# Expert feed-forward in 11 tiles of 256 columns, 1 KB load rows and pieces of 2048

## The chip, the cores and the metric

The kernel runs on one core of one Trainium2 chip, as one program with its instructions written out for each engine: TensorE (matrix products), VectorE, ScalarE, GpSimd and SyncE, which issues the loads. The metric is the device time of one execution in microseconds (us), lower is better. Before the change the median of three runs is 1602.17 us (1600.12 to 1602.78).

## The reference

Two layers over 256 tokens of width 1024, all in float32. Layer 0 is an RWKV-7 time mix beside attention over 256 memory tokens, then a dense gated feed-forward. Layer 1 is a stick-breaking attention beside memory attention, then a mixture of 8 experts, of which each token uses two. The change touches the experts alone:

```python
def swiglu(x, w_gate_up, w_down):
    gate, up = jnp.split(x @ w_gate_up, 2, axis=-1)
    return (jax.nn.silu(gate) * up) @ w_down

logits = _f32(x @ w_router)
top_logits, top_idx = lax.top_k(logits, TOP_K)
top_w = jax.nn.softmax(top_logits, axis=-1)
...
for e in range(N_EXPERTS):
    y = y + combine[..., e:e + 1] * swiglu(x, w_gate_up[e], w_down[e])
```

An expert has 1024 x 5632 weights for gate and up (2816 each) and 2816 x 1024 for down: 34.6 MB, 276.8 MB for the eight.

## The kernel before

**Precision.** Every large product is made of three in float32r. A matrix is split in a hi part (a copy in float32r) and a lo part (the matrix less hi); `product` (line 660) issues hi x hi, hi x lo and lo x hi into one PSUM bank through `mm` (line 624). Weights are therefore touched by three engines: a DMA brings them raw, ScalarE copies hi (line 1138), VectorE subtracts lo (line 1932 for the experts).

**Passes.** The experts are worked in passes, one expert each (up to three extra passes if an expert has over 128 tokens; with these inputs there are none). A pass takes the up to 128 tokens of its expert as columns of XGH/XGL, made by products with a dispatch matrix ("gather", ring uses 4 to 7), and adds its result back to the tokens with the transposed dispatch matrix ("scatter", ring uses 0 to 3) in tiles 1 and 2 of the next pass. Two PSUM banks serve the ring; the outputs of the down products stand in banks 2 and 3.

**Tiles and pieces.** A pass before has FT = 22 tiles of 128 feed-forward columns. A tile has three pieces of 1024 columns by 128 partitions: two hold gate and up (4 of the 8 blocks of the model width each, 128 gate and 128 up columns per block), the third holds the 128 rows of down. `plan_pass` gives their order: gate/up of tile j, then down of tile j - 2. Raw weights lie in 8 slots of 3 pieces; split weights in a ring of 6 pieces (WH, WL). TensorE makes for each tile 24 products of 256 columns (gate in one half of the bank, up in the other), a transpose of the 128 columns of h, and 6 products of 512 columns for down.

**Order.** Each engine's order is written out in its `expert(p)`. TensorE: first piece of tile j, transpose of h of tile j - 1, second piece, down of tile j - 2. ScalarE: up to 3 hi pieces, the copy of the transposed h, silu. VectorE: up to 3 lo pieces, the lo part of the transposed h, h = silu x up. A hi piece waits (`piece_used`) until TensorE has used the piece in its ring place. VectorE's next pieces run ahead into the next pass (`follow`).

**Loads.** SyncE runs `pass_loads`: for each tile two issues for gate and up (line 595, 512 KB each, rows of 128 columns = 512 B) and one for down (line 597, 512 KB, rows of 4 KB). A load waits (`lo_done`) until VectorE has split what stood in the slot. The first loads of the experts are issued at 680 us, while the last norm and the routing of layer 1 are still computed.

## Time and profile before

| | us |
|---|---|
| median of the timed runs | 1602.17 |
| span of the profiled execution | 1598.2 |
| TensorE busy in it | 1487.1 |
| VectorE busy | 1143.1 |
| ScalarE busy | 934.0 |
| DMA, 355.40 MB, mean over the span | 222 GB/s |

The profile is of one execution; its span goes from the first to the last instruction, and the timed runs lie a few us above it. "Busy" of TensorE is not a measure of how well it is used, since products overlap in the records. PE is TensorE, PEld its weight loads, DVE VectorE, ACT ScalarE, SP SyncE (SPq: its queue of DMA issues), POOL GpSimd. "DMA share" is the mean busy share of the 16 DMA engines and can exceed 1, as packets overlap.

### The profile page before, as it was taken

The page shows a single profiled execution, that of the slowest core. Times are in us where ns is not written, and L with a number is a line of the kernel's source. Part 1 is how long each engine was busy: PE and PEld are TensorE (multiplying, and loading weights), DVE is VectorE, ACT ScalarE, POOL GpSimd, SP SyncE. Part 2 cuts the span into 40 slices and gives each one's busy share as a digit, 9 for nine tenths or more (in the row PEclk, how much of TensorE's full clock was granted, in tenths as well). Part 3 has the DMA queues.
Part 4 walks back from the last instruction along what each step waited for, and adds up shares of the span by engine and source line. Part 5 has one row for each costly group of instructions (what it writes and reads, how often), then busy time and mean ns, then how long its engine had stood idle before and what let it go on. Part 6 is the DMA issues. An engine that isn't in the chain of part 4 may idle for free.

```text
span 1598.2 us, 30275 instructions
## 1 busy us (share of the span) xinstructions
PE 1487.1 (93%) x10529; PEld 1363.6 (85%) x10529; DVE 1143.1 (72%) x1784; ACT 934.0 (58%) x1619; POOL 137.8 (9%) x201
## 2 busy tenths in 40 slices
PE   7998999889999799979999999999999999999993
PEld 7886889779999698768999999998898898988982
DVE  4487564664545554269989989898888887988883
ACT  4655443434444345526777777777776776767761
POOL 2424121210000100220000000000000000000001
PEclk9999999889999899988999999999999999999996
DMA  9431000097564251098999999999999999999991
GB/s 302 140 106 54 1 1 1 1 261 229 171 196 130 95 164 47 2 289 249 327 310 321 321 323 322 321 321 321 321 322 323 321 321 321 321 322 322 322 296 57
DMA packets 478179, 355.40 MB, mean 222 GB/s; under 512 B 11340, under 2 KB 450698, under 8 KB 478090
## 3 DMA queue, kind: packets, MB, share of 16 engines
q1 hardware_dynamic: 478090, 354.26, 76.9%
q8 instruction: 50, 0.82, 0.2%
q14 instruction: 39, 0.32, 0.1%
HBM read 353.17 MB, written 1.05 MB: 222 GB/s over the span
## 4 chain that ended last, share of the span: by engine, by line
PE 54%; SPq 28%; DVE 7%; issue 5%; DMA 3%; ACT 2%; POOL 1%; DVEq 0%; ACTq 0%
PE bank L624 52%; SPq L597 15%; SPq L595 12%; DMA raw<-in_exp_gate_up 2%; DVE w_lo L1932 1%; ACT w_hi L1138 1%; DVE x_tok L1751 1%; PE bank L640 1%; PE bank L1105 0%; DVE x_tok L1746 0%; DVE w_lo L1511 0%; DVE kr L1693 0%; DMA ln_rows<-in_mem 0%; SPq L588 0%; DVE px L1691 0%
## 5 line engine op out<-in xcount | busy, mean ns | idle before, releaser
L1138 ACT ACTIVATE w_hi<-raw 128x1024 fp32r<-128x1024 f32 x660 | 657.2, 1052 | 121.4 <-DMA raw<-in_exp_gate_up 78.6
L1932 DVE TENSOR_TENSOR w_lo<-raw,w_hi 128x1024 fp32r<-128x1024 f32 x528 | 617.6, 1220 | 96.5 <-ACT w_hi L1138 94.7
L624 PE MATMUL bank<-w_hi,gathered_hi 128*128 128x256 f32 x1408 | 410.2, 291 | 0.9 <-ACT slot_weight_next L1138 0.4
L624 PE MATMUL bank<-w_hi,gathered_lo 128*128 128x256 f32 x1408 | 394.5, 280 | 0.0
L624 PE MATMUL bank<-w_lo,gathered_hi 128*128 128x256 f32 x1408 | 394.0, 280 | 0.0
L624 PEld LDWEIGHTS bank<-w_hi,gathered_hi 128*128 128x128 f32 x1408 | 265.8, 189 | 8.7 <-issue 1.1
L624 PEld LDWEIGHTS bank<-w_lo,gathered_hi 128*128 128x128 f32 x1408 | 266.3, 189 | 7.3
L624 PEld LDWEIGHTS bank<-w_hi,gathered_lo 128*128 128x128 f32 x1408 | 265.8, 189 | 0.0
L1511 DVE TENSOR_TENSOR w_lo<-raw,w_hi 128x1024 fp32r<-128x1024 f32 x132 | 158.5, 1237 | 61.4 <-ACT w_hi L1138 61.0
L624 PE MATMUL bank<-w_hi,operand_hi 128*128 128x256 f32 x528 | 153.1, 290 | 4.3 <-DVE operand_lo L1516 4.2
L624 PE MATMUL bank<-w_lo,operand_hi 128*128 128x256 f32 x528 | 150.3, 285 | 0.0
L624 PE MATMUL bank<-w_hi,operand_lo 128*128 128x256 f32 x528 | 150.2, 285 | 0.0
L624 PE MATMUL bank<-w_hi,exp_ht_hi 128*128 128x512 f32 x352 | 139.4, 396 | 0.0
L624 PE MATMUL bank<-w_lo,exp_ht_hi 128*128 128x512 f32 x352 | 139.4, 396 | 0.0
L624 PE MATMUL bank<-w_hi,exp_ht_lo 128*128 128x512 f32 x352 | 139.1, 395 | 0.0
L1464 ACT ACTIVATE exp_silu<-bank 128x128 f32<-128x128 f32 x176 | 48.5, 275 | 125.2 <-PE bank L624 125.1
L624 PEld LDWEIGHTS bank<-w_hi,operand_hi 128*128 128x128 f32 x528 | 102.2, 193 | 6.9 <-issue 4.5
L624 PEld LDWEIGHTS bank<-w_lo,operand_hi 128*128 128x128 f32 x528 | 102.2, 194 | 0.9
L624 PEld LDWEIGHTS bank<-w_hi,operand_lo 128*128 128x128 f32 x528 | 102.2, 193 | 0.0
L624 PE MATMUL bank<-px 128*128 128x128 f32 x624 | 83.2, 282 | 7.2 <-DVE px L1691 5.8
L624 PEld LDWEIGHTS bank<-px 128*128 128x128 f32 x624 | 74.2, 192 | 13.4 <-DVE px L1691 8.8
L624 PE MATMUL bank<-operand_hi,w_hi 128*128 128x256 f32 x288 | 84.4, 293 | 0.2 <-DVE operand_lo L1516 0.2
(334 smaller groups left out, 2253.1 us busy)
## 6 DMA issues: line engine op xcount, KB each, us to landing
raw<-in_exp_gate_up SPq DMA_DIRECT2D x352, 512.0 KB, 7.2
raw<-in_exp_down SPq DMA_DIRECT2D x176, 512.0 KB, 7.7
raw<-in_ffn_gate_up SPq DMA_DIRECT2D x44, 512.0 KB, 5.3
raw<-in_a_w_in_first SPq DMA_DIRECT2D x11, 1024.0 KB, 5.7
raw<-in_ffn_down SPq DMA_DIRECT2D x22, 512.0 KB, 7.1
raw<-in_w_o SPq DMA_DIRECT2D x8, 1024.0 KB, 5.1
raw<-in_w_kv_shared SPq DMA_DIRECT2D x6, 1024.0 KB, 5.0
raw<-in_mem_kv SPq DMA_DIRECT2D x4, 1024.0 KB, 10.2
```

Of the source, the lines that this page charges most:

```text
L595: sp.dma_start(raw_gu(off)[:, :, g, :], w[e, :, :, g, P * m:P * m + P]).then_inc(raw_in[s], 16)
L597: sp.dma_start(RAW[:, off + 2 * PIECE:off + SLOT], exp_down[0][e, P * m:P * m + P, :]).then_inc(down_in[s], 16)
L624: return nc.tensor.matmul(out, lhsT, rhs, start=start, stop=stop, skip_group_check=True)
L640: last = nc.tensor.transpose(b[:, k * T + t * P:k * T + t * P + P], src[:, t, (2 * q + k) * P:(2 * q + k + 1) * P], ID[:, :])
L1138: return nc.scalar.activation(out, in_, ACT.Copy)
L1464: nc.scalar.activation(ES[:, :], bank[j % 2][:, 0:P], ACT.Silu).then_inc(es_ready, 1)
L1511: v.tensor_tensor(WL[:, q % PIECES, :], RAW[:, at:at + PIECE], WH[:, q % PIECES, :].bitcast(F32), ALU.subtract).then_inc(lo_done, 1)
L1751: v.scalar_tensor_tensor(part(t, half), part(t, half), RS[:, t:t + 1], GB[:, 1, HALF * half:HALF * half + HALF], ALU.mult, ALU.add).then_i ...
L1932: v.tensor_tensor(WL[:, r % PIECES, :], RAW[:, at:at + PIECE], WH[:, r % PIECES, :].bitcast(F32), ALU.subtract).then_inc(lo_done, 1)
```

## The change

A tile becomes 256 feed-forward columns (MW), so a pass has MT = 11 tiles; a piece becomes 2048 columns (MPIECE). The raw slots are 3 of 3 x 2048 columns, the ring of split pieces has 4 places (a memory region of its own, over the old ring and the last two raw slots; buffers of h move beside it). Rows of the gate and up loads are 256 columns, 1 KB; issues per pass fall from 66 to 33, each of 1 MB. A gate/up product is 512 columns wide and fills a whole bank; h is transposed in two products; down has 12 products of 512 columns in a tile. Down of tile j - 1 follows tile j (before: j - 2). Since 33 pieces don't divide by 4, `plan_ring` skips three places in a pass, at its quarters. The gather for the next pass is made in one block between the last transposes and the last down. On ScalarE and VectorE the copy of the transposed h comes between the second and the third piece of an iteration. ScalarE waits for all earlier pieces to be used before its first expert piece, since the regions overlap.

```diff
+MW = 256
+MT = FF // MW
+MPIECE = 4 * 2 * MW
+MPIECES = 4
+MSLOT = 3 * MPIECE
+MSLOTS = 3
...
 def plan_pass():
 
     pieces = []
-    for j in range(FT):
+    for j in range(MT):
         pieces += [(j, 0), (j, 1)]
-        if j >= 2:
-            pieces.append((j - 2, 2))
-    return pieces + [(FT - 2, 2), (FT - 1, 2)]
-
-
-MOE_SLOT = [j % SLOTS for j in range(FT)]
+        if j >= 1:
+            pieces.append((j - 1, 2))
+    return pieces + [(MT - 1, 2)]
+
+
+MOE_SLOT = [j % MSLOTS for j in range(MT)]
+
+
+def plan_ring(n):
+
+    places, free = [], 0
+    while free % MPIECES or len(places) < n:
+        if len(places) in (n // 4, n // 2, 3 * n // 4) and free - len(places) < -n % MPIECES and places[-1] == free - 1:
+            free += 1
+        places.append(free)
+        free += 1
+    before = []
+    for at in places:
+        held = [r for r in range(n) if places[r] % MPIECES == at % MPIECES and places[r] < at]
+        before.append(held[-1] if held else max(r for r in range(n) if places[r] % MPIECES == at % MPIECES) - n)
+    return [at % MPIECES for at in places], before
...
+        mh = Region(base + 4 * MSLOTS * MSLOT, base + 4 * MSLOTS * MSLOT + 8192)
+        ES = mh("exp_silu", [P, MW])
+        EH = mh("exp_h", [P, MW])
+        EHH = mh("exp_ht_hi", [P, 2, MW], F32R)
+        EHL = mh("exp_ht_lo", [P, 2, MW], F32R)
+        mw = Region(base + 4 * MSLOTS * MSLOT + 8192, base + 4 * (SLOTS * SLOT + 2 * PIECES * PIECE))
+        MWH = mw("exp_w_hi", [P, MPIECES, MPIECE], F32R)
+        MWL = mw("exp_w_lo", [P, MPIECES, MPIECE], F32R)
...
-        AHEAD = 6
+        AHEAD = MPIECES
...
-                    off = SLOT * s
+                    off = MSLOT * s
                     if part == 0:
+                        gu = RAW[:, off:off + 2 * MPIECE].rearrange("p (k g c) -> p k g c", k=KT, g=2)
                         for g in range(2):
-                            sp.dma_start(raw_gu(off)[:, :, g, :], w[e, :, :, g, P * m:P * m + P]).then_inc(raw_in[s], 16)
+                            sp.dma_start(gu[:, :, g, :], w[e, :, :, g, MW * m:MW * m + MW]).then_inc(raw_in[s], 16)
                     else:
-                        sp.dma_start(RAW[:, off + 2 * PIECE:off + SLOT], exp_down[0][e, P * m:P * m + P, :]).then_inc(down_in[s], 16)
+                        dn = RAW[:, off + 2 * MPIECE:off + MSLOT].rearrange("p (q d) -> p q d", q=2)
+                        rows = exp_down[0][e, MW * m:MW * m + MW, :].rearrange("(q p) d -> p q d", q=2)
+                        sp.dma_start(dn, rows).then_inc(down_in[s], 16)
...
             def expert(p):
-                for j in range(FT + 2):
-                    if j < FT:
-
-                        pe.wait_ge(eh_ready, p * FT + (j - 1 + MOE_H0))
+                for j in range(MT + 1):
+                    if j < MT:
+
+                        pe.wait_ge(eh_ready, p * MT + (j - 1 + MOE_H0))
                         if j == 0:
                             pe.wait_ge(*ring_count(p - 1, 5))
                             pe.wait_ge(*ring_count(p - 1, 7))
                     for pc in range(2):
-                        if j < FT:
+                        if j < MT:
                             r = GU_AT[j] + pc
                             pe.wait_ge(lo_done, p * PP + (NF + r + 1))
-                            wh = WH[:, r % PIECES, :].rearrange("p (k c) -> p k c", k=4)
-                            wl = WL[:, r % PIECES, :].rearrange("p (k c) -> p k c", k=4)
+                            wh = MWH[:, RING_AT[r], :].rearrange("p (k c) -> p k c", k=4)
+                            wl = MWL[:, RING_AT[r], :].rearrange("p (k c) -> p k c", k=4)
                             for kk in range(4):
                                 k = 4 * pc + kk
-                                last = product(bank[j % 2][:, 0:T], XGH[:, k, :], XGL[:, k, :], wh[:, kk, :], wl[:, kk, :],
+                                last = product(bank[j % 2][:, :], XGH[:, k, :], XGL[:, k, :], wh[:, kk, :], wl[:, kk, :],
                                                k == 0, k == KT - 1)
                             last.then_inc(piece_used, 1)
-                        if pc == 0 and 1 <= j <= FT:
-                            if j == FT:
-
-                                pe.wait_ge(disp_ready, p * 3 + 6)
-                                pe.wait_ge(cur_ready, p + 2)
-                                gather(p, (4, 5))
-                            pe.wait_ge(eh_ready, p * FT + (j + MOE_H0))
-                            pe.wait_ge(eth_lo, p * FT + (j - 2 + MOE_H0))
-                            nc.tensor.transpose(bank[4 + 3 * ((j - 1) % 2)][:, 0:P], EH[:, :], ID[:, :]).then_inc(et_ready, 1)
+                        if pc == 0 and j:
+                            pe.wait_ge(eh_ready, p * MT + (j + MOE_H0))
+                            pe.wait_ge(eth_lo, p * MT + (j - 2 + MOE_H0))
+                            for q in range(2):
+                                last = nc.tensor.transpose(bank[4 + 3 * ((j - 1) % 2)][:, P * q:P * q + P],
+                                                           EH[:, P * q:P * q + P], ID[:, :])
+                            last.then_inc(et_ready, 1)
+                    if j == MT:
+                        pe.wait_ge(disp_ready, p * 3 + 6)
+                        pe.wait_ge(cur_ready, p + 2)
+                        gather(p, (4, 5, 6, 7))
                     if j in (1, 2):
                         scatter(p, (0, 1) if j == 1 else (2, 3))
-                    if j >= 2:
-                        pe.wait_ge(eth_lo, p * FT + (j - 1 + MOE_H0))
-                        r = DOWN_AT[j - 2]
+                    if j:
+                        pe.wait_ge(eth_lo, p * MT + (j + MOE_H0))
+                        r = DOWN_AT[j - 1]
                         pe.wait_ge(lo_done, p * PP + (NF + r + 1))
-                        for half in range(2):
-                            n = slice(512 * half, 512 * half + 512)
-                            last = product(bank[2 + half][:, :], EHH[:, j % 2, :], EHL[:, j % 2, :],
-                                           WH[:, r % PIECES, n], WL[:, r % PIECES, n], j == 2, j == FT + 1)
+                        for q in range(2):
+                            cut = slice(P * q, P * q + P)
+                            for half in range(2):
+                                n = slice(D * q + 512 * half, D * q + 512 * half + 512)
+                                last = product(bank[2 + half][:, :], EHH[:, (j - 1) % 2, cut], EHL[:, (j - 1) % 2, cut],
+                                               MWH[:, RING_AT[r], n], MWL[:, RING_AT[r], n],
+                                               j == 1 and q == 0, j == MT and q == 1)
                         last.then_inc(piece_used, 1)
-                    if j == FT:
-                        gather(p, (6, 7))
                 gather_slots(p)
...
-                    act.wait_ge(piece_used, p * PP + (NF + r - PIECES + 1))
-                    at = SLOT * s + PIECE * pc
-                    copy(WH[:, r % PIECES, :], RAW[:, at:at + PIECE]).then_inc(hi_done, 1)
+                    act.wait_ge(piece_used, p * PP + (NF + RING_BEFORE[r] + 1))
+                    at = MSLOT * s + MPIECE * pc
+                    copy(MWH[:, RING_AT[r], :], RAW[:, at:at + MPIECE]).then_inc(hi_done, 1)
 
             def expert(p, follow):
                 done = AHEAD
                 nc.scalar.preload_act_table(ACT.Silu)
-                for j in range(FT + 1):
-                    upto = min(GU_AT[min(j, FT - 1)] + PIECES, PP)
-                    hi_parts(p, done, upto)
+                for j in range(MT + 1):
+                    upto = GU_AT[j] + MPIECES if j < MT else PP
+                    hi_parts(p, done, max(upto - 1, done))
+                    if j == MT:
+                        follow(lambda: hi_parts(p + 1, 0, 1))
+                    if j:
+                        act.wait_ge(et_ready, p * MT + j)
+                        copy(EHH[:, (j - 1) % 2, :], bank[4 + 3 * ((j - 1) % 2)][:, 0:MW]).then_inc(eth_hi, 1)
+                    hi_parts(p, max(upto - 1, done), upto)
                     done = max(done, upto)
-                    if j == FT - 1:
-                        follow(lambda: hi_parts(p + 1, 0, 1))
-                    if j == FT:
-                        follow(lambda: hi_parts(p + 1, 1, 3))
-                        gathered(p)
-                    if j:
-                        act.wait_ge(et_ready, p * FT + j)
-                        copy(EHH[:, (j - 1) % 2, :], bank[4 + 3 * ((j - 1) % 2)][:, 0:P]).then_inc(eth_hi, 1)
-                    if j < FT:
+                    if j < MT:
                         act.wait_ge(piece_used, p * PP + (NF + GU_AT[j] + 2))
-                        act.wait_ge(eh_ready, p * FT + (j + MOE_H0))
-                        nc.scalar.activation(ES[:, :], bank[j % 2][:, 0:P], ACT.Silu).then_inc(es_ready, 1)
+                        act.wait_ge(eh_ready, p * MT + (j + MOE_H0))
+                        nc.scalar.activation(ES[:, :], bank[j % 2][:, 0:MW], ACT.Silu).then_inc(es_ready, 1)
                     if j == 0:
 
                         act.wait_ge(piece_used, p * PP + NF)
                         act.wait_ge(cur_ready, p + 1)
                         out_hi(p)
-                follow(lambda: hi_parts(p + 1, 3, 5))
+                gathered(p)
+                follow(lambda: hi_parts(p + 1, 1, 3))
                 gathered_slots(p)
-                follow(lambda: hi_parts(p + 1, 5, AHEAD))
-
+                follow(lambda: hi_parts(p + 1, 3, AHEAD))
+
+            act.wait_ge(piece_used, NF)
...
             def expert(p, follow):
                 done = AHEAD
-                for j in range(FT + 1):
+                for j in range(MT + 1):
                     if j in (2, 3):
 
                         dve.wait_ge(ring_dve, p * RING_DVE + RING_DVE0)
                         scattered(p, (0, 1) if j == 2 else (2, 3))
-                    upto = min(GU_AT[min(j, FT - 1)] + PIECES, PP)
-                    lo_parts(p, done, upto)
-                    done = max(done, upto)
-                    if j == FT - 1:
+                    upto = GU_AT[j] + MPIECES if j < MT else PP
+                    lo_parts(p, done, max(upto - 1, done))
+                    if j == MT:
                         follow(lambda: lo_parts(p + 1, 0, 1))
-                    if j == FT - 3:
+                    if j == MT - 2:
 
                         dve.wait_ge(ring2_ready, ring_ready(p - 1, 9))
                         dispatch(p + 1)
-                    if j == FT:
-                        follow(lambda: lo_parts(p + 1, 1, 3))
                     if j:
-                        dve.wait_ge(eth_hi, p * FT + j)
-                        low(EHL[:, (j - 1) % 2, :], bank[4 + 3 * ((j - 1) % 2)][:, 0:P], EHH[:, (j - 1) % 2, :]).then_inc(eth_lo, 1)
-                    if j < FT:
-                        dve.wait_ge(es_ready, p * FT + (j + 1))
+                        dve.wait_ge(eth_hi, p * MT + j)
+                        low(EHL[:, (j - 1) % 2, :], bank[4 + 3 * ((j - 1) % 2)][:, 0:MW], EHH[:, (j - 1) % 2, :]).then_inc(eth_lo, 1)
+                    lo_parts(p, max(upto - 1, done), upto)
+                    done = max(done, upto)
+                    if j < MT:
+                        dve.wait_ge(es_ready, p * MT + (j + 1))
                         if j:
-                            dve.wait_ge(et_ready, p * FT + j)
-                        v.tensor_tensor(EH[:, :], ES[:, :], bank[j % 2][:, P:T], ALU.mult).then_inc(eh_ready, 1)
+                            dve.wait_ge(et_ready, p * MT + j)
+                        v.tensor_tensor(EH[:, :], ES[:, :], bank[j % 2][:, MW:2 * MW], ALU.mult).then_inc(eh_ready, 1)
                     if j == 0:
                         out_lo(p)
-                follow(lambda: lo_parts(p + 1, 3, 4))
                 gathered(p)
-                follow(lambda: lo_parts(p + 1, 4, AHEAD))
+                follow(lambda: lo_parts(p + 1, 1, 3))
+                follow(lambda: lo_parts(p + 1, 3, AHEAD))
```

## Rows read from the trace of the kernel before

**Rows 1.** the page, part 2: GB/s moved in the 40 slices of the span.
```profile
GB/s 302 140 106 54 1 1 1 1 261 229 171 196 130 95 164 47 2 289 249 327 310 321 321 323 322 321 321 321 321 322 323 321 321 321 321 322 322 322 296 57
```

**Rows 2.** stretches: each engine's busy us (instructions), TensorE clock, DMA share, GB/s.
```profile
842.00:926.00 84.00, 84.00 (x607) 78.78 (x606) 77.20 (x101) 63.56 (x98) 0.00 (x0) 1.00 1.14 322
1122.00:1229.50 107.50, 103.72 (x728) 94.85 (x728) 91.17 (x121) 76.84 (x118) 1.28 (x2) 1.00 1.14 321
```

**Rows 3.** chain of waits in the second pass: start, us, what.
```profile
847.38 0.11 PE bank L1105
847.49 4.20 PE bank L624 x30
```

**Rows 4.** SyncE's queue in order of time, fourth pass.
```profile
1051.09 2.66 SPq L597 DMA_DIRECT2D raw<-in_exp_down  x1
...
1055.97 2.65 SPq L597 DMA_DIRECT2D raw<-in_exp_down  x1
```

**Rows 5.** TensorE in order of time: start, us, instruction (pass starts, slot transposes).
```profile
725.42 0.58 PE L624 MATMUL bank<-w_hi,gathered_hi 128*128 128x256 f32 x1
...
828.59 0.38 PE L1059 MATMUL bank<-ident,dispatch 128*128 128x128 f32 x2
...
829.17 0.37 PE L624 MATMUL bank<-w_hi,gathered_hi 128*128 128x256 f32 x1
...
930.52 0.37 PE L624 MATMUL bank<-w_hi,gathered_hi 128*128 128x256 f32 x1
...
1566.42 0.38 PE L1059 MATMUL bank<-ident,dispatch 128*128 128x128 f32 x2
```

**Rows 6.** SyncE's issues, and stretches with one kind of load.
```profile
17.09 27.07 SPq L550 DMA_DIRECT2D raw<-in_a_w_in_first  x6
680.23 7.45 SPq L595 DMA_DIRECT2D raw<-in_exp_gate_up  x6
22.00:28.00 6.00, 6.00 (x55) 6.00 (x54) 2.10 (x2) 2.49 (x3) 0.00 (x0) 1.00 1.10 350
684.00:692.00 8.00, 8.00 (x69) 8.00 (x68) 1.44 (x3) 0.00 (x0) 0.00 (x0) 1.00 1.19 294
```

**Rows 7.** TensorE and ScalarE in order of time, in the fourth pass.
```profile
1050.39 0.28 PE L624 MATMUL bank<-w_hi,gathered_hi 128*128 128x256 f32 x1
...
1051.33 0.28 PE L624 MATMUL bank<-w_hi,gathered_lo 128*128 128x256 f32 x1
1051.44 0.39 PE L624 MATMUL bank<-w_hi,exp_ht_hi 128*128 128x512 f32 x1
1051.72 0.28 ACT L1464 ACTIVATE exp_silu<-bank 128x128 f32<-128x128 f32 x1 [1.05 <-PE bank L624]
...
1052.60 0.39 PE L624 MATMUL bank<-w_hi,exp_ht_lo 128*128 128x512 f32 x1
...
1054.24 0.27 PE L1105 MATMUL bank<-ident,exp_h 128*128 128x128 f32 x1
...
1054.75 0.25 ACT L1138 ACTIVATE exp_ht_hi<-bank 128x128 fp32r<-128x128 f32 x1
```

**Rows 8.** groups of instructions by shape: busy us, mean ns, idle before.
```profile
L1138 ACT ACTIVATE operand_hi<-x_tok 128x2048 fp32r<-128x2048 f32 x1 | 1.9, 1909 | 3.1 <-PE bank L624 3.1
L1516 DVE TENSOR_TENSOR operand_lo<-x_tok,operand_hi 128x2048 fp32r<-128x2048 f32 x1 | 2.3, 2285 | 0.0
L1138 ACT ACTIVATE px<-bank 128x256 f32<-128x256 f32 x48 | 18.4, 383 | 38.2 <-PE bank L624 38.1
L1700 DVE TENSOR_TENSOR px<-px,bank 128x256 f32<-128x256 f32 x48 | 20.2, 421 | 16.9 <-PE bank L624 16.0
```

**Rows 9.** ScalarE, then VectorE, ahead of the first pass.
```profile
710.81 2.93 ACT L1138 ACTIVATE w_hi<-raw 128x1024 fp32r<-128x1024 f32 x3
716.13 0.60 ACT L1138 ACTIVATE gathered_hi<-bank 128x512 fp32r<-128x512 f32 x1 [2.39 <-PE bank L624]
...
724.14 6.89 DVE L1932 TENSOR_TENSOR w_lo<-raw,w_hi 128x1024 fp32r<-128x1024 f32 x6
```

More of the change, by code:

```diff
@@ L286, in program @@
         raw_in = [sem(f"raw_in{s}") for s in range(SEMS)]
-        down_in = [sem(f"down_in{s}") for s in range(SLOTS)]
+        down_in = [sem(f"down_in{s}") for s in range(MSLOTS)]
         hi_done, lo_done, piece_used = sem("hi_done"), sem("lo_done"), sem("piece_used")
@@ L372, in program @@
         MOE_BASE = list(sem_count)
-        PER_PASS = [MOE_SLOT.count(s) for s in range(SLOTS)]
+        PER_PASS = [MOE_SLOT.count(s) for s in range(MSLOTS)]
         pass_pieces = plan_pass()
         PP = len(pass_pieces)
-        DOWN_AT = {j: pass_pieces.index((j, 2)) for j in range(FT)}
-        GU_AT = {j: pass_pieces.index((j, 0)) for j in range(FT)}
+        RING_AT, RING_BEFORE = plan_ring(PP)
+        DOWN_AT = {j: pass_pieces.index((j, 2)) for j in range(MT)}
+        GU_AT = {j: pass_pieces.index((j, 0)) for j in range(MT)}
         last_use = {}
```

10 lines of the change are left out of this document (3 added, 7 removed).

## The prediction

> **What bounds the kernel now.** I read the page first, its DMA and clock lines above all, then the stretches of the expert passes, the chain of waits inside them, the SyncE queue, and last single rows for durations.
>
> The eight expert passes are 842 us (725.4 to 1567.0) of the 1598.2 us span (marks below), and what the change touches lies in them; the rest keeps its code. In the page's slices 22 to 38 the DMA moves 321 to 323 GB/s, slice after slice [rows 1]. In the stretches it is the same 322 GB/s at a DMA share of 1.14, whether TensorE is busy for the whole stretch (842 to 926) or for 103.7 us of 107.5 (1122 to 1229.5) [rows 2]. So the transfers run at their own limit in both. The chain of waits tells the two regimes apart. Early it is nothing but TensorE, a tile each 4.32 us (4.20 or 4.21 for 30 products, 0.11 for a transpose) [rows 3]. From about 965 us on it goes through SyncE's queue, whose down issues are 4.88 us apart: a tile of 1.573 MB each 4.89 us is 322 GB/s [rows 4].
>
> Pass starts on TensorE: 725.42, 829.17, 930.52 [rows 5]. The second pass is 101.35 us, the first 103.75; that one began at the lower of TensorE's two clocks (1.2 GHz: its first product is recorded with 0.58 us, the same product of the next pass with 0.37 [rows 5]). The last pass ends its slot work 0.58 us after 1566.42 (as 829.17 follows 828.59), at 1567.0; so the last six passes took 636.5 us, 106.1 each, against 101.35 when TensorE sets the pace. They are 28.4 us over it in sum; the eight slots loaded before the passes (12.6 MB) are what let the first two run ahead. The passes are bound by DMA at 322 GB/s, with TensorE 5% behind it.
>
> **The change, part by part.**
>
> *Load rows of 1 KB.* The bytes stay (34.6 MB a pass). Per two old tiles, 2.097 MB of gate and up came in 4096 pieces of 512 B and now come in 2048 of 1 KB; the 1.049 MB of down keep their 4 KB. Where only 512 B rows were in flight (six gate/up issues from 680.23) the rate was 294 GB/s; where only 1 KB rows were (first-layer weights, 22 to 28 us) it was 350, at a lower share (1.10 against 1.19) [rows 6]. From the old tile: 1.049 MB at 294 is 3.57 us, so 0.524 MB of down takes the other 1.32 of 4.89. A new tile is then 2.097/350 = 5.99 plus 2.64, 8.63 us, or 365 GB/s: 95 us a pass. Bounds: no gain at all, 9.78 us a tile (322 GB/s), and everything at 350, 9.0 us. I take 8.63, since both its rows are of this kernel's loads and the 322 is the same with idle and with busy engines.
> Here the row differs from a rule. The Trainium skill (DMA: Bandwidth & Descriptors, Specifications) gives 512 B as the smallest transfer for line rate; by that alone doubling the rows gives nothing and the passes stay at 322 GB/s. That is the slower rival below. The trace, with 294 beside 350, speaks against it.
>
> *Products of 512 columns.* 48 products of 256 become 24 of 512. Eight starts of 256 take 0.94 us (1050.39 to 1051.33), five of 512 take 1.16 (1051.44 to 1052.60) [rows 7]: 0.117 and 0.232 to 0.233, so nothing is won per column. A new tile is 36 x 0.2327 = 8.38 plus two transposes (0.11 each) = 8.60 us, against 2 x 4.32 = 8.64. Eleven tiles are 94.6; scatter adds 8 x 0.233 = 1.9, gather 32 products of 128 at 0.11 = 3.6, slots 0.6. Sum 100.7. The old pass has the same terms, 95.0 + 6.1 = 101.1, and takes 101.35, 0.25 of it idle. Bounds: 100.7 (nothing idle), and a wait at each tile, below.
>
> *Pieces of 2048.* ScalarE has a copy of 128x2048 at 1.91 us and VectorE a subtraction of that size at 2.29 [rows 8], against 2.93 for three and 6.89 for six of 1024 [rows 9]; the next starts some 0.1 before the recorded end. 256 columns out of PSUM are 0.38 and 0.42 [rows 8]. Per new tile VectorE has 3 x 2.2 + 2 x 0.34 = 7.3 us, ScalarE 3 x 1.8 + 2 x 0.3 = 6.0, of 8.60. Neither is the bound by sum; the question is order, since both take their work in a written order and a piece in hand cannot be put aside. With 0 at the end of TensorE's second gate/up piece of tile j-1: TensorE does down j-2 (to 2.79), first piece of j (5.58), transposes (5.80), second piece (8.59), down j-1. ScalarE: silu 0.28 to 0.66 (0.28 is what lies between the start of the product behind and silu, 1051.44 to 1051.72 [rows 7]), piece (j,1) to 2.5, piece (j-1, down) to 4.3, then it waits for the transposes (0.5 from the last one's start to the copy, 1054.24 to 1054.75 [rows 7]), copy 6.2 to 6.6, piece (j+1,0) to 8.4, silu again at 8.87. VectorE: h to 2.5, piece (j,1) to 4.8, down piece to 7.0, low part of h to 7.4, piece (j+1,0) 8.5 to 10.75. TensorE wants these at 5.80, 11.4 for the last, and 8.59 for the two between. Slacks 1.0, 0.65 and 1.2 to 1.6 us. So TensorE waits for none of it; if a hand-over costs 0.65 more than I take, each further 0.1 us costs 88 x 0.1 = 9 us. With the scatters' additions on VectorE (two of 0.68 in tiles 2 and 3) I find the least slack 0.2 us; the skipped places of the ring ask for the piece three back and cost under 0.3 on ScalarE, which the waits above cover.
> Here too a rule of the Trainium skill (Perfetto Trace Analysis, Optimizing Scalar/DVE Operations) speaks against the change: breaking instructions up may let work finish sooner where ScalarE and VectorE aren't full but leave bubbles elsewhere. By it the larger pieces would open the bubbles; by the ladder the slack is there. It is the second rival.
>
> *Between passes.* Gather moves behind the last transposes in one block, ahead of the last down. Its lo part waits for ScalarE's copies of the hi part: gather 3.7 us in place of 3.56. The next pass's second piece is ready on VectorE near 10.0 after the zero above, and TensorE wants it at 12.9; the first is ready at 4.8 and wanted at 10.1. Nothing is late. I take 101.1 us a pass, in between 100.7 and the old 101.35.
>
> *Slots and loads.* Three slots of 3.15 MB in place of eight of 1.57: 9.4 MB loaded ahead, 3.15 less. A slot's gate and up are asked for near 4.8 in the ladder and used 18.9 us later; they take 6 to 8. Over a pass the loads lose 0.03 us a tile and win 6 at the boundary. So at 8.63 us DMA is no longer late anywhere; the fewer bytes ahead cost nothing while TensorE sets the pace, and 3.15 MB / 322 = 9.8 us if DMA still did. SyncE has 3 issues for 6.
>
> *Start.* The first lo piece, on VectorE from 724.14 after the routing work [rows 9], takes 2.29 for 1.2: TensorE starts 1.1 us later. ScalarE's three hi pieces run in front of its first gather copy, which came 2.4 us after the third one's end [rows 9]; three times 0.86 more is 2.6, so the copy comes 0.2 later, and TensorE's lo part of the gather is not the last thing before 724.14 (VectorE's routing chain is). At nothing. The tail behind 1567.0 (31.2 us: branches, last norm) is unchanged.
>
> **The sum.** New end of the passes: 725.4 + 1.1 + 103.5 + 7 x 101.1 = 1537.7, where it was 1567.0: 29.3 us less. Span 1598.2 - 29.3 = 1568.9. The three timed runs have a median of 1602.17, 4.0 over the profiled span; with these 4.0 the forecast is 1572.9 us.
>
> **Rivals.**
> 1. *DMA gets no faster* (slower than before). The end of the passes hangs on bytes again. Against the old kernel: 3.15 MB less loaded ahead, 9.8 us; the first slot free 2 us later (two lo pieces of 2.2 for two of 1.2); after the last byte one hi and one lo piece of double size, 2 us. In sum 14 us, 1616, plus any pause of the DMA while a slot of 3.15 MB is not yet free: 1612 to 1628. For it: 322 in every stretch. Against it: 350 beside 294. It decides below the rate at which 34.6 MB take 101.1 us, 342 GB/s, and the sign turns near 325. Chance 0.07.
> 2. *The coarse order leaves a wait at each tile*: 0.1 to 0.3 us beyond the slack, 9 to 26 us of the gain gone, 1582 to 1599. For it: slacks of 0.2 to 0.65 in the tightest hand-overs. Against it: in the old order, with VectorE busy 77.2 of 84 us (92%; 85% by the sum above for the new), TensorE is busy for all of 842 to 926 [rows 2]. Chance 0.13; a fifth of it lands within 0.2%.
> 3. *DMA in between*, 326 to 340 GB/s on the mix, if 1 KB rows at a 22 KB pitch from the experts go slower than those at the front: 1578 to 1600. Chance 0.06.
> 4. *The change doesn't do what it says*, for example TensorE granted its lower clock in stretches now that it is never idle: the granted clock is 1.00 in the stretches where it is fully busy [rows 2]. Chance 0.02, slower.
>
> Forecast: 0.72, own range 1568 to 1578. A change within 0.2% (3.2 us) is about what a measurement can't tell from none. Faster: 0.72 + 0.10 + 0.05 = 0.87; same 0.04; slower 0.09. The range for 8 in 10 is 1566 to 1590: it takes in 100.7 a pass without any idling, and rivals 2 and 3 by half.
>
> **What would show it.** In the changed profile: DMA share clearly under 1.14 in the expert slices and 340 GB/s or so, bounded by demand; busy TensorE throughout; pass starts 101 apart; ScalarE's wait for gate and up near zero; starts of 512-column products 0.233 apart; hi and lo pieces at 1.9 and 2.3 us; the chain TensorE from 727 to 1538. If passes are 107 or more with the chain in SyncE's queue, the DMA step is wrong; if TensorE waits for VectorE's lo pieces or h with DMA idle, the ladder is wrong; if the start comes over 3 us later, the start is.

## The result, and the profile after

The changed kernel takes 1561.3 us (median of 4 runs, 1560.7 to 1562.8) against 1601.3 before (4 runs, 1600.1 to 1602.8): a ratio of 0.9749, 95% interval 0.9735 to 0.9762. It is faster, as forecast, and by 40.0 us where 29.3 were forecast. The forecast was 1572.9 us with 1566 to 1590 as its range, so the time lies 4.7 us below the lower end. Its profiled execution took 1560.8 us, with a span of 1559.0.

The page of the changed kernel: span, part 1, the rate in 40 slices, the shares of the chain by engine, two groups, two kinds of load. The GB/s line answers to [rows 1].

```profile
span 1559.0 us, 23066 instructions
PE 1467.1 (94%) x8417; PEld 1259.6 (81%) x8417; DVE 1116.9 (72%) x1344; ACT 898.4 (58%) x1179; POOL 138.8 (9%) x201
GB/s 298 138 127 55 1 1 1 1 184 235 217 168 170 136 109 108 1 175 131 355 294 366 368 314 364 340 343 364 313 368 347 331 368 314 366 368 311 366 267 30
PE 90%; DVE 6%; issue 2%; ACT 1%; POOL 1%; DMA 0%; SPq 0%; DVEq 0%; ACTq 0%
L1966 DVE TENSOR_TENSOR exp_w_lo<-raw,exp_w_hi 128x2048 fp32r<-128x2048 f32 x264 | 599.8, 2290 | 73.9 <-ACT exp_w_hi L1172 72.3
L1172 ACT ACTIVATE exp_w_hi<-raw 128x2048 fp32r<-128x2048 f32 x264 | 498.6, 1911 | 18.8 <-PE bank L655 18.8
raw<-in_exp_gate_up SPq DMA_DIRECT2D x176, 1024.0 KB, 9.1
raw<-in_exp_down SPq DMA_DIRECT2D x88, 1024.0 KB, 11.3
```

What to see: the flat 321 to 323 GB/s of [rows 1] has become a line that goes up and down between 311 and 368. A level in every slice was the DMA at its limit; steps are the DMA following what TensorE asks for. The chain says the same: SyncE's queue, 28% of the span before, holds 0% of it, and TensorE went from 54% to 90%. The pieces of 2048 take 1.91 and 2.29 us, the durations read from [rows 8].

Stretches of the changed kernel (columns as in [rows 2]): us, then busy us (instructions) of TensorE, its weight loads, VectorE, ScalarE and GpSimd, TensorE's clock, DMA share, GB/s.

```profile
842.00:926.00 84.00, 84.00 (x392) 68.80 (x391) 75.26 (x57) 59.83 (x50) 1.37 (x2) 1.00 1.01 342
1122.00:1222.00 100.00, 100.00 (x465) 81.85 (x464) 87.86 (x66) 72.36 (x63) 1.37 (x2) 1.00 1.01 346
1460.00:1500.00 40.00, 40.00 (x180) 32.43 (x179) 35.35 (x24) 28.95 (x23) 0.00 (x0) 1.00 1.08 365
```

TensorE is busy for all of each stretch at its upper clock (1.00, 2.4 GHz), and from 730 to 1529 us its instructions wait for no other engine. 34.6 MB in a pass of 100.07 us are 346 GB/s, the rate of the middle stretch: the loads deliver what TensorE consumes. Where they catch up, after a boundary between passes, they reach 365.

TensorE in order of time (start, us, instruction), the marks that answer to [rows 5]: first product, the slot products that close passes one, two and eight, the slot transposes of the last, and the first product of the tail.

```profile
727.45 0.80 PE L655 MATMUL bank<-exp_w_hi,gathered_hi 128*128 128x512 f32 x1 [1.19 <-DVE exp_w_lo L1966]
...
828.97 0.50 PE L655 MATMUL bank<-combine_of_slot_tok,dispatch 128*128 128x1 f32 x4
...
929.04 0.50 PE L655 MATMUL bank<-combine_of_slot_tok,dispatch 128*128 128x1 f32 x4
...
1529.24 0.38 PE L1090 MATMUL bank<-ident,dispatch 128*128 128x128 f32 x2
1529.46 0.50 PE L655 MATMUL bank<-combine_of_slot_tok,dispatch 128*128 128x1 f32 x4
1541.81 0.79 PE L655 MATMUL bank<-out_hi,dispatch_t 128*128 128x512 f32 x1 [11.85 <-issue]
```

From 828.97 to 929.04 is one pass, 100.07 us, and (1529.46 - 828.97) / 7 is 100.07 too: all seven are alike, where the old ones went from 101.35 up to 107.67. The last number in brackets is a gap that the profile gives to no releaser ("issue"); it matters below.

The chain inside a pass, answering to [rows 3]: a tile is 8.32 us for 36 products and 0.22 for two transposes, 8.54 in all, for 2 x 4.32 before.

```profile
857.14 8.32 PE bank L655 x36
865.46 0.22 PE bank L1132 x2
```

### The profile page after: what moved, and what is told of

Same layout as the page of the kernel before. It is cut to its first block, busy times and chain, and to the rows that moved or that the text cites. A ratio compares the mean times of both kernels' runs of the same rounds, so it can differ in the third digit from the quotient of the medians.

```text
span 1559.0 us, 23066 instructions
## 1 busy us (share of the span) xinstructions
PE 1467.1 (94%) x8417; PEld 1259.6 (81%) x8417; DVE 1116.9 (72%) x1344; ACT 898.4 (58%) x1179; POOL 138.8 (9%) x201
## 4 chain that ended last, share of the span: by engine, by line
PE 90%; DVE 6%; issue 2%; ACT 1%; POOL 1%; DMA 0%; SPq 0%; DVEq 0%; ACTq 0%
PE bank L655 87%; PE bank L1132 1%; DVE x_tok L1785 1%; PE bank L671 1%; DVE x_tok L1780 0%; DVE w_lo L1545 0%; DMA ln_rows<-in_mem 0%; PE bank L983 0%; DVE bn L1763 0%; POOL rstd L2127 0%; DVE operand_lo L1550 0%; DVE px L1725 0%; DVE kr L1727 0%; DVE extra_is L1920 0%; DVE al L1724 0%
## 5 line engine op out<-in xcount | busy, mean ns | idle before, releaser
L1966 DVE TENSOR_TENSOR exp_w_lo<-raw,exp_w_hi 128x2048 fp32r<-128x2048 f32 x264 | 599.8, 2290 | 73.9 <-ACT exp_w_hi L1172 72.3
L1172 ACT ACTIVATE exp_w_hi<-raw 128x2048 fp32r<-128x2048 f32 x264 | 498.6, 1911 | 18.8 <-PE bank L655 18.8
L655 PE MATMUL bank<-exp_w_hi,gathered_hi 128*128 128x512 f32 x704 | 286.5, 407 | 1.2 <-DVE exp_w_lo L1966 1.2
L655 PE MATMUL bank<-exp_w_lo,gathered_hi 128*128 128x512 f32 x704 | 278.7, 396 | 0.0
L655 PE MATMUL bank<-exp_w_hi,gathered_lo 128*128 128x512 f32 x704 | 278.3, 395 | 0.0
L1545 DVE TENSOR_TENSOR w_lo<-raw,w_hi 128x1024 fp32r<-128x1024 f32 x132 | 158.5, 1237 | 61.8 <-ACT w_hi L1172 61.5
L1172 ACT ACTIVATE w_hi<-raw 128x1024 fp32r<-128x1024 f32 x132 | 133.6, 1054 | 40.3 <-PE bank L655 21.7
L655 PEld LDWEIGHTS bank<-exp_w_hi,gathered_hi 128*128 128x128 f32 x704 | 132.7, 188 | 29.3 <-DVE exp_w_lo L1966 1.3
L655 PE MATMUL bank<-exp_w_hi,exp_ht_lo 128*128 128x512 f32 x352 | 137.5, 391 | 0.0
L655 PE MATMUL bank<-exp_w_hi,exp_ht_hi 128*128 128x512 f32 x352 | 137.5, 391 | 0.0
L655 PE MATMUL bank<-exp_w_lo,exp_ht_hi 128*128 128x512 f32 x352 | 137.0, 389 | 0.0
L655 PEld LDWEIGHTS bank<-w_lo,operand_hi 128*128 128x128 f32 x528 | 101.9, 193 | 0.9
```

What stands on the lines that cost most here:

```text
L655: return nc.tensor.matmul(out, lhsT, rhs, start=start, stop=stop, skip_group_check=True)
L1172: return nc.scalar.activation(out, in_, ACT.Copy)
L1545: v.tensor_tensor(WL[:, q % PIECES, :], RAW[:, at:at + PIECE], WH[:, q % PIECES, :].bitcast(F32), ALU.subtract).then_inc(lo_done, 1)
L1966: v.tensor_tensor(MWL[:, RING_AT[r], :], RAW[:, at:at + MPIECE], MWH[:, RING_AT[r], :].bitcast(F32), ALU.subtract).then_inc(lo_done, 1)
```

## The experiments

In each, "pass" is the distance between two neighbouring slot products, as in the fence above. The kernel before, run beside them, had medians of 1600.4, 1601.8 and 1600.8 us in three groups, and 1600.7 in its one run beside the four kernels marked "one run" below.

**Is it the row size? Undone in the changed kernel.**

```diff
-    sp.dma_start(gu[:, :, g, :], w[e, :, :, g, MW * m:MW * m + MW]).then_inc(raw_in[s], 16)
+    for h in range(2):
+        sp.dma_start(gu[:, :, g, P * h:P * h + P],
+                     w[e, :, :, g, MW * m + P * h:MW * m + P * h + P]).then_inc(raw_in[s], 16)
...
```

> The changed kernel with one part undone: gate and up are loaded in rows of 128 columns (512 B), two issues of 512 KB where one of 1 MB was; tiles, products, pieces and slots stay. Theory (the row size carries the gain): the DMA falls back to 321 or 322 GB/s, the passes hang on bytes, and with 3.15 MB less loaded ahead the time is 1612 to 1628 us, slower than before. Rival (larger pieces and products carry it): the time stays at 1561 to 1575.

Measured 1616.6 us (1614.0 to 1617.6), ratio 1.0098 (1.0081 to 1.0115): 1.0% slower than before. A stretch of it and, in order of time on TensorE, two neighbouring slot products:

```profile
1122.00:1229.50 107.50, 101.87 (x465) 81.44 (x464) 86.64 (x67) 71.89 (x63) 1.40 (x2) 1.00 1.15 321
```

```profile
938.69 0.50 PE L657 MATMUL bank<-combine_of_slot_tok,dispatch 128*128 128x1 f32 x4
...
1046.21 0.50 PE L657 MATMUL bank<-combine_of_slot_tok,dispatch 128*128 128x1 f32 x4
```

The old rate (321 GB/s, share 1.15) and the old pass (107.52) are back at once. Tiles, pieces, products and slots are those of the change; the rows of gate and up are half as long, and with them each issue is half as large (512 KB for 1 MB). In this arrangement that is worth 55.3 us.

**The loads alone, in the kernel before.** Two neighbouring tiles' gate and up are loaded together, in rows of 1 KB and issues of 1 MB; everything else stays in tiles of 128.

```diff
-    sp.dma_start(raw_gu(off)[:, :, g, :], w[e, :, :, g, P * m:P * m + P]).then_inc(raw_in[s], 16)
+    sp.dma_start(gu[:, :, g, :], w[e, :, :, g, P * m:P * m + 2 * P]).then_inc(raw_in[s], 16)
...
-    copy(WH[:, r % PIECES, :], RAW[:, at:at + PIECE]).then_inc(hi_done, 1)
+    src, dst = raw_piece(s, pc), WH[:, r % PIECES, :]
...
+    copy(dst, src).then_inc(hi_done, 1)
...
```

> The kernel before with one part done alone: gate and up of two neighbouring tiles come in one pair of issues with rows of 256 columns (1 KB); 22 tiles, 256-column products, pieces of 1024 and all other loads stay. Theory (row size carries it): TensorE sets the pace in all eight passes at 101.3 us each, 28 us less than before, 1572 to 1575 us; what is missing to the changed kernel is 7 passes x 1.3 us and some 2 us in the tail. Rival: no gain by itself, about 1600.

Measured 1571.3 us (1569.1 to 1573.4), ratio 0.9812 (0.9796 to 0.9828); the same two views:

```profile
1122.00:1229.50 107.50, 107.40 (x773) 100.43 (x773) 97.00 (x130) 80.74 (x125) 1.27 (x2) 1.00 1.00 342
```

```profile
932.55 0.50 PE L634 MATMUL bank<-combine_of_slot_tok,dispatch 128*128 128x1 f32 x4
...
1033.92 0.50 PE L634 MATMUL bank<-combine_of_slot_tok,dispatch 128*128 128x1 f32 x4
```

This removes 29.1 of the 40.0 us, and the pass is 101.37 us, the pace TensorE had in the kernel before when it was not held up (101.35). The loads alone turn the bound from DMA to TensorE. What is left, 10 us, is in TensorE's own work and in the tail.

Rows and issue size changed together in both experiments, and no run has 1 KB rows in issues of 512 KB. For the loads of down the two can be told apart, since their rows stayed at 4 KB: they come in issues of 512 KB in the kernel before (321 to 322 GB/s) and in this one (364 over 1150 to 1190 us), and of 1 MB in rows512 (321) and in the changed kernel (365). The rate went with the rows of gate and up and not with the size of the down issues. A stretch of this kernel (columns as in [rows 2]):

```profile
1150.00:1190.00 40.00, 40.00 (x290) 37.53 (x289) 36.95 (x48) 29.59 (x46) 0.00 (x0) 1.00 1.08 364
```

So the row length is the likely cause; that the size of the gate and up issues has no part in it is not shown.

**The order of pieces: what slack is there?** One extra copy on ScalarE between the copy of h's hi part and the last hi piece, in the inner ten tiles: of 256 columns, then of 1024.

```diff
+    for n in range(1 if 0 < j < MT else 0):
+        copy(SCR[:, :], SI[:, :, :].rearrange("p a c -> p (a c)"))
...
```

> The changed kernel with one more copy of 128x256 (0.42 us, 0.33 to the next start) on ScalarE in tiles 1 to 10, between the copy of the transposed h and the last hi piece, the place where the hand-over ScalarE to VectorE to TensorE is tightest by the prediction (0.65 us, 0.58 counted from the transposes). Theory (that slack is there): unchanged, 1560 to 1564 us. Rival (the hand-over is already at its end): 80 x 0.33 = 26 us more, about 1587.

> As the kernel with one more copy of 128x256, but a copy of 128x1024 (1.05 us, 0.95 to the next start). Theory (slack of 0.5 to 0.65 us): 0.3 to 0.45 us a tile are over it, 24 to 36 us in 80 tiles, 1585 to 1597. Rival A (much more slack than I count): unchanged. Rival B (none): 76 us, 1637.

With 256 columns 1560.7 us (1560.4 to 1561.8), no change. With 1024 columns 1587.2 us (1582.4 to 1591.1), ratio 0.9923 (0.9906 to 0.9941), and the waits now have a row for TensorE. Its waits from 857 to 917 (us in total, times, longest) and two neighbouring slot products:

```profile
PEld bank L657 <- DVE exp_w_lo L1970: 3.1, 7, 0.5
```

```profile
1240.99 0.50 PE L657 MATMUL bank<-combine_of_slot_tok,dispatch 128*128 128x1 f32 x4
...
1344.20 0.50 PE L657 MATMUL bank<-combine_of_slot_tok,dispatch 128*128 128x1 f32 x4
```

103.2 us a pass is 3.1 more, 0.31 for each of ten tiles. The copy holds ScalarE for 0.95 us (from its start to the next piece's), so some 0.64 us of it were covered. The forecast's tightest regular hand-over had 0.65. (The 0.2 us that it found in the two tiles with the scatters' additions were not tried by themselves.) ScalarE and VectorE of the changed kernel, in order of time:

```profile
960.13 0.39 ACT L1496 ACTIVATE exp_silu<-bank 128x256 f32<-128x256 f32 x1 [0.69 <-PE bank L655]
960.41 3.71 ACT L1172 ACTIVATE exp_w_hi<-raw 128x2048 fp32r<-128x2048 f32 x2
965.79 0.39 ACT L1172 ACTIVATE exp_ht_hi<-bank 128x256 fp32r<-128x256 f32 x1 [1.67 <-PE bank L1132]
966.07 1.91 ACT L1172 ACTIVATE exp_w_hi<-raw 128x2048 fp32r<-128x2048 f32 x1
```

```profile
962.35 4.50 DVE L1966 TENSOR_TENSOR exp_w_lo<-raw,exp_w_hi 128x2048 fp32r<-128x2048 f32 x2 [0.25 <-ACT exp_w_hi L1172]
966.76 0.42 DVE L1550 TENSOR_TENSOR exp_ht_lo<-bank,exp_ht_hi 128x256 fp32r<-128x256 f32 x1
968.01 2.29 DVE L1966 TENSOR_TENSOR exp_w_lo<-raw,exp_w_hi 128x2048 fp32r<-128x2048 f32 x1 [0.83 <-ACT exp_w_hi L1172]
```

This is the forecast's ladder: silu, two pieces, a wait for the transposes (1.67), h's hi part, one piece. Each bracket is ScalarE or VectorE waiting for TensorE or for each other, none the reverse. So 0.31 us of extra work (start of the small copy to the next start) cost nothing, and 0.95 cost 0.31 a tile. The Trainium skill (Perfetto Trace Analysis, Optimizing Scalar/DVE Operations) says that breaking up instructions may let work finish sooner where ScalarE and VectorE are not saturated but cause bubbles on other engines. The larger pieces caused no such bubble here; one of 0.31 us a tile came only with the larger copy, and no run broke the pieces up again to remove it.

**The products: width or place?** The pass was 100.07, not 101.1. One candidate is the wider product, the other is where the change put its buffers. First, gate and up products again in halves of 256:

```diff
-    last = product(bank[j % 2][:, :], XGH[:, k, :], XGL[:, k, :], wh[:, kk, :], wl[:, kk, :],
-                   k == 0, k == KT - 1)
+    for h in range(2):
+        c = slice(MW * h, MW * h + MW)
+        last = product(bank[j % 2][:, c], XGH[:, k, :], XGL[:, k, :], wh[:, kk, c], wl[:, kk, c],
+                       k == 0 and h == 0, k == KT - 1)
```

> The changed kernel with the gate and up products issued in two halves of 256 columns into the same bank (48 of 256 for 24 of 512 in a tile); loads, pieces and order stay. Theory (time goes by columns): the pass stays at 100.0 to 100.3 us and the time at 1561 to 1564. Rival (each product has a fixed cost, which the 512-column products save): over 5 ns for each of the 2112 products more, 11 us or more, 1572 and up.

Then the region of h and its transposes 32 bytes on in each partition, as a test of place:

```diff
+        mh.at += 32
         EHH = mh("exp_ht_hi", [P, 2, MW], F32R)
```

> The changed kernel with the two buffers of the transposed h (EHH, EHL), the stationary operands of the down products, moved by 32 bytes off their 64-byte place; nothing else. Theory (the place of the stationary operand sets the distance): down products go from 0.2266 to 0.233 us apart, a tile from 8.54 to 8.61 or 8.62, a pass from 100.07 to about 100.9, and the time up by 6 to 8 us, to 1567 to 1569 us. Rival (the down products are closer for another reason, such as what ScalarE does beside them): unchanged, 1561.

And the region of the gathered tokens (me) moved by 32 bytes, to a multiple of 64:

```diff
-        me = Region(mk_at, limit)
+        me = Region((mk_at + 63) // 64 * 64, limit)
```

> The changed kernel with the region of the gathered tokens (XGH, XGL, dispatch and output buffers) begun on a multiple of 64 bytes; it stands 32 bytes off one. Theory (the place of the stationary operand sets the distance of products: the down products, whose stationary operand moved to a 64-byte place, are 0.2266 us apart, the gate/up ones 0.2335): gate and up go to 0.2266 too, 24 x 0.007 x 88 = 15 us less, 1544 to 1550 us. Rival (the distance has another cause): unchanged, 1561.

Measured: narrow 1562.4 us (1559.8 to 1567.3), ratio 0.9753 (0.9725 to 0.9781), pass 100.40; shift_h 1565.7 (1565.2 to 1567.8), 0.9777 (0.9759 to 0.9794), pass 100.70; align 1551.5 (1549.9 to 1552.5), 0.9695 (0.9679 to 0.9711), pass 98.77. The chain inside a pass of narrow, of shift_h and of align, each in a fence of its own:

```profile
858.35 8.35 PE bank L655 x60
```

```profile
857.24 8.38 PE bank L656 x36
```

```profile
862.66 8.20 PE bank L655 x36
```

The same 36 products take 8.38, 8.32 or 8.20 us by where one operand's buffers lie (h's transposes in shift_h, the gathered tokens in align). Mean distances from one start to the next within a kind of product, over 857 to 929 us: down products 0.2328 before and 0.2328 in shift_h, but 0.2268 in the changed kernel; gate and up products of 512 columns 0.2331 in the changed kernel, 0.2279 in align. With shift_h the sum 8.60 x 11 + 6.1 = 100.7 of the forecast comes out exactly. So the 0.63 us a pass that the forecast lacked comes from where the change happened to put h's transposes, not from width: halves of 256 cost 0.03 us a tile. The sizes expected for shift_h and align missed all the same: shift_h cost 4.4 us, not 6 to 8, and align won 9.8 for 15, since gate and up came down to 0.2279 and not to 0.2266.

**How far does the explanation by place go?** The changed kernel with me at a multiple of 512 bytes; all buffers 32 bytes on; me 96 and me 64 bytes on; and the 32-byte move of align in two other kernels, the one with halves of 256 and the old one with 1 KB rows.

```diff
-        me = Region(mk_at, limit)
+        me = Region((mk_at + 511) // 512 * 512, limit)      # align512
+        me = Region(mk_at + 96, limit)                      # me96, and + 64: me64
...
-        base = (base + 31) // 32 * 32
+        base = (base + 31) // 32 * 32 + 32                  # base32
```

> The changed kernel with the region of gathered tokens begun on a multiple of 512 bytes, where 64 gave 1551.5 us. Theory (what counts is the 64-byte place): the same, 1550 to 1553, products 0.2267 us apart. Rival (a coarser place counts further, toward 512 columns / 2.4 GHz = 0.2133): a pass under 98 us, 1540 or less.

> The kernel before (22 tiles, pieces of 1024, 256-column products) with the 1 KB rows alone, and the region of gathered tokens and h begun on a multiple of 64 bytes. Theory (rows and placement are all there is, the larger tile and piece bring next to nothing): gate/up and down both 3% closer, 2.5 us a pass, 98.7 to 99.2 us a pass, 1549 to 1554 us, the same as the changed kernel with that placement (1551.5). Rival (the larger tile has its own gain): 1556 or more.

> The changed kernel with every buffer of the program moved by 32 bytes together. Theory A (the absolute place counts): the down products leave 0.2266 us for 0.233, and gate/up, whose stationary operand then stands where it stood in the kernel with 1551.5 us, go from 0.2335 to 0.2267; a pass 99.6 us or so. Theory B (only how the operands stand to each other counts): nothing changes, a pass of 100.07 us.

> The changed kernel with the region of gathered tokens moved by 96 bytes (by 32 it gave passes of 98.77 us, by 352 of 99.88). If any multiple of 64 bytes is good but multiples of 512 are not: gate/up 0.2267 us apart and passes of 98.8 us. If only the place by 32 is good (128 past a multiple of 256): 99.9 to 100.1 us.

> The changed kernel with the region of gathered tokens moved by 64 bytes, so that it stays 32 off a multiple of 64. If such a place is slow whatever else: products 0.2335 us apart and passes of 100.1 us. If not: anything below 99.5.

> The changed kernel with both the 256-column products and the gathered tokens moved by 32 bytes. In the kernel before with 1 KB rows the same 32 bytes cost 0.9 us a pass (101.34 to 102.29), in the changed one they won 1.3. If the width of the product turns the sign: over 100.4 us a pass. If it doesn't (the moving operand's place does): 99.1 us, 1.3 less than the 100.4 of the narrow kernel.

| kernel | median us | typical pass us |
|---|---|---|
| changed kernel | 1561.3 | 100.07 |
| align (+32) | 1551.5 | 98.77 |
| me64 | 1560.4 (one run) | 100.10 |
| me96 | 1564.3 (one run) | 100.35 |
| align512 | 1561.3 | 99.88 |
| base32 | 1560.6 (one run) | 100.07 |
| narrow | 1562.4 | 100.40 |
| narrow_align | 1575.7 (one run) | 101.91 |
| old_rows1k | 1571.3 | 101.34 |
| old_rows1k_align | 1579.1 | 102.29 |

A multiple of 64 bytes is not the rule: align512 has one and gains next to nothing, and me96, which has one too, is 0.28 us a pass slower than the changed kernel, outside both of its expectations. old_rows1k_align missed its forecast by 25 us and went the other way (1579.1 for 1549 to 1554, where old_rows1k had 1571.3). Moving everything by 32 bytes changes nothing (base32), so by this one run it is the place of the operands to one another. And the same 32 bytes that win 1.3 us a pass with products of 512 columns lose 1.5 with products of 256. The passes behind those two verdicts, of narrow and of narrow_align:

```profile
930.47 0.50 PE L655 MATMUL bank<-combine_of_slot_tok,dispatch 128*128 128x1 f32 x4
...
1030.87 0.50 PE L655 MATMUL bank<-combine_of_slot_tok,dispatch 128*128 128x1 f32 x4
```

```profile
932.49 0.50 PE L655 MATMUL bank<-combine_of_slot_tok,dispatch 128*128 128x1 f32 x4
...
1034.40 0.50 PE L655 MATMUL bank<-combine_of_slot_tok,dispatch 128*128 128x1 f32 x4
```

Which places are good, and why, stays open: these runs give the effect and its size, and no rule. No run moves an operand while the other engines stand still, so whether their work has a part in it is open too.

**The tail.** Behind the last pass TensorE stands 11.9 us with no releaser ("issue"), 13.9 before. There the engines pass the code of three extra passes that are not executed with this input. With code of one only, and then with the three conditions nested, so that one branch passes all:

```diff
-            for j in range(EXTRA):
-                with pe.If(n_extra > j):
-                    expert(EXPERTS + j)
+            for j in range(XP):                 # one_extra: XP = 1
...
+            def extra(j):                       # nested, on every engine
+                if j < EXTRA:
+                    with pe.If(n_extra > j):
+                        expert(EXPERTS + j)
+                        extra(j + 1)
...
```

> The changed kernel with the code of two of the three extra passes left out on every engine; none of that code runs with these inputs, so no instruction that is executed changes but branches. Theory (the 2 us that the tail lost come from stepping over less written-out code, since the changed pass is shorter): TensorE's idle time behind the last pass, 12.0 us, falls by another 3 to 8 us and the time to 1553 to 1558. Rival (the tail is fixed): 1561.

> The changed kernel with the three conditional extra passes nested in each other on every engine, so that one branch steps over all of their code, where three in a row did; no code is left out. Theory (each branch over a large block costs a few us): the gap between the last pass and the closing scatter on TensorE falls from 12 to 3 to 6 us, the time to 1551 to 1556. Rival (the cost goes by the size of what is stepped over): unchanged, 1561.

Waits behind the last pass (us in total, times, longest), first the kernel before, then the changed kernel, one_extra and nested:

```profile
PE bank L624 <- issue: 13.9, 1, 13.9
ACT out_hi L1430 <- issue: 9.2, 1, 9.2
```

```profile
PE bank L655 <- issue: 11.9, 1, 11.9
ACT out_hi L1464 <- issue: 3.1, 1, 3.1
```

```profile
PE bank L656 <- DVE out_lo L1951: 3.1, 1, 3.1
DVE out_lo L1951 <- ACT out_hi L1465: 4.2, 1, 4.2
ACT out_hi L1465 <- issue: 0.7, 1, 0.7
```

```profile
PE bank L663 <- DVE out_lo L1962: 5.3, 1, 5.3
DVE out_lo L1962 <- ACT out_hi L1476: 6.3, 1, 6.3
ACT out_hi L1476 <- issue: 2.8, 1, 2.8
```

one_extra took 1550.7 us (1550.6 to 1551.9), ratio 0.9690 (0.9674 to 0.9706): 10.0 less in the span, 8.7 of it in this gap (11.9 to 3.1 or 3.2) and 0.9 in an earlier start of the passes. nested took 1555.2 (1553.6 to 1558.7), 0.9705 (0.9689 to 0.9722). one_extra came out below the 1553 to 1558 expected of it, nested inside its 1551 to 1556.

So at least 8.7 of the 11.9 us are the passing of unexecuted code. But in the last two kernels the gap has another end: TensorE's first product behind it starts when VectorE has made out_lo, which waited for ScalarE's out_hi. The 3.1 and 5.3 us are therefore upper bounds of what TensorE still needs for the code. For TensorE, the same code behind one branch instead of three took at most 5.3 us for 11.9. ScalarE's own idle time went another way: nesting left 2.8 of 3.1 us, less code left 0.7, and the kernel before, with 22 tiles to a pass, had 9.2. What the cost goes by on each engine stays open.

**The best version.** Nested conditions as above, and all buffers behind the constants at a multiple of 64 bytes:

```diff
+        main.at = (main.at + 63) // 64 * 64
         mk_at = main.at
```

> The changed kernel with two things: the region behind the constants (memory keys, gathered tokens, dense feed-forward buffers and lanes) begun on a multiple of 64 bytes, and the extra passes nested. Theory: 10 us from the first as already measured for the gathered tokens alone, some 1 to 4 more in the dense feed-forward and the lanes, 5 to 10 from the second: 1536 to 1546 us. Rival (the two share a gain, or nesting brings nothing): 1547 to 1552.

1541.6 us (1539.1 to 1542.1), ratio 0.9619 (0.9602 to 0.9636), pass 98.77. The two gains add: the changed kernel's span of 1559.0, less 10.3 in the eight passes (98.77 against 100.07 each) and 6.4 in the gap, is 1542.3; the profiled execution has 1540.1, and the 2.2 between them are its earlier first product (725.28 for 727.45). That start differs by more than this between executions, so what the new places bring ahead of the experts is not shown.

## Why the prediction was right in direction and short in size

Right:
- The DMA step. 8.63 us a tile, 365 GB/s, was worked out from two rows; 365 is what the catch-up stretch shows, and the longer rows, in issues twice as large, give 29.1 us in the old kernel. The rule of the Trainium skill (DMA: Bandwidth & Descriptors, Specifications) that 512 B is enough for line rate does not fit these loads: 321 GB/s with 512 B rows beside the 4 KB ones, up to 365 with 1 KB rows, which came in issues of 1 MB for 512 KB.
- Rival 1's price. Taken as a change without faster DMA, rows512 came at 1616.6, in its 1612 to 1628.
- The ladder. No wait of TensorE from 730 to 1529 us, slack 0.64 measured for 0.65.
- Nothing won per column: with halves of 256 a tile takes 8.35 us for 8.32, and the time is the same within its interval.
- The start: the first product came 2.0 us later than before (727.45 for 725.42), of which 1.0 had passed before any changed work (the first expert load is issued at 681.23 for 680.23) and 1.0 is the larger first piece, forecast 1.1.

Wrong, in order of size, as parts of 12.1 us (1572.9 - 1560.8, the profiled execution):
- **"I take 101.1 us a pass, in between 100.7 and the old 101.35."** It was 100.07. Of the 1.03, 0.4 was idle time that I put on top of my own sum though the ladder had just shown none; none came. The other 0.63 was the term 36 x 0.2327: the 12 down products of a tile, sized 0.2327 from a row, came 0.2268 apart (the other 24 at 0.2331), and a tile took 8.54 for 8.60. 7.2 us over seven passes.
- **The first pass, 103.5.** From the first product to the end of its slot work it took 101.9: the same 1.0 us, and 0.6 less lost at its start. 1.6 us.
- **"with these 4.0 the forecast is 1572.9"**. The 4.0 was a median of three runs over the span of one profiled run, and that run was the fastest of them (1600.12, 1.9 over its span). The difference between runs was taken for a cost around the span. In every kernel run here, each run is 1.7 to 1.9 over its own span; the profiled run of the changed kernel is 1.8 over: 2.2 us.
- **"The tail behind 1567.0 (31.2 us: branches, last norm) is unchanged."** 29.2. The step called the tail unchanged, but the change halves the tiles in the unexecuted passes as well, and TensorE passes them in 11.9 us for 13.9 (13.4 in old_rows1k, which keeps the old tiles). The row stands in the trace before, as "issue", and has no place in the sum. 2.0 us.
- The other way, that first load 1.0 us later. The same point differs by several us between executions: the first product comes at 726.52 in one_extra and at 731.88 in nested, with the same code ahead of it.

7.2 + 1.6 + 2.2 + 2.0 - 1.0 = 12.0. The mechanism was right (faster loads, then TensorE as the bound, no wait for the larger pieces); four terms of the sum were mis-sized, all four too long. What left the range too narrow was its lower end: it held 100.7 a pass with an unchanged tail, and 100.7 was called a bound though its term for the products rested on one row at one placement.

## What to carry to other kernels

Where a transfer rate is flat from slice to slice, look at the rows in flight and find a stretch of the same trace with larger ones; here their two rates gave the new one. When the bound moves to TensorE, the distance of its products becomes the price of everything, and here 3% of it hung on where buffers lie; so try a few placements by 32 bytes after each change of layout, and give the sum that much room on both sides. Forecast a difference of spans, add to it the median of the runs shown, and look at the waits of the tail too: here TensorE and ScalarE both stood while they passed code that is not executed.

## What the runs showed of the hardware

- Moving one operand's buffers by 32 bytes in each partition changed the distance of 512-column products between 0.2268 us (down, changed kernel) and 0.2328 (shift_h), or between 0.2331 (gate and up, changed kernel) and 0.2279 (align); of 256-column products between 0.1168 (narrow) and 0.1196 (narrow_align). It is relative place (all buffers together: nothing, in one run), and a good place at one width was a bad one at the other. Its cause is open.
- Passing the code of three unexecuted passes one after the other held TensorE for 11.9 us; with nested conditions it was 5.3 at most, with one pass's code 3.1 at most.
- The mix of 512 B and 4 KB rows moved 321 to 322 GB/s, that of 1 KB and 4 KB rows up to 365, whether the 4 KB rows came in issues of 512 KB or of 1 MB.
